# Expert lists of 64 places, two experts on two halves of the array, weights in longer runs

## The chip, the core and the metric

The kernel runs on one core of a Trainium2 chip. Its time is the device time of one execution, in microseconds (us). TensorE (PE) multiplies on a 128 by 128 array; PEld is its weight load. VectorE (DVE), ScalarE (ACT) and GpSimd (POOL) work on elements, SyncE (SP) issues most of the DMA transfers. The granted clock of TensorE has two levels, 2.4 GHz (shown as 1.00) and 1.2 GHz (0.50).

## What is computed

One trunk layer of a diffusion backbone over 128 context and 512 latent tokens, 640 together, of width 1024, all in float32. The change is in its second half, the mixture of experts:

```python
p_grp = softmax(h @ w_router_group + b_router_group)          # 4 groups
p_top, g_idx = top_k(p_grp, 1)
le_sel = expert logits (h @ w_router_expert + b) of that group  # 8 experts
w_top, e_idx = top_k(softmax(le_sel), 2)
gates = w_top / sum(w_top) * p_top, at expert g_idx * 8 + e_idx
hidden = silu(h @ w_exp_gate[e]) * (h @ w_exp_up[e])           # 1024 -> 256, 32 experts
out = sum over e of (hidden * gates[e]) @ w_exp_down[e]        # 256 -> 1024
```

Each token goes to two of 32 experts: 1280 places in all. The kernel computes each expert only for the tokens that chose it.

## The kernel before

The stages run one after the other, each in a block that ends when all engines have: conditioning, a Mamba scan, a DeltaNet scan, their merge (up to about 2150 us), and then the three that matter here.

`route` forms the residual and the normed input h2 of each 128-token tile, stores h2 to `h2d`, computes the logits, picks two experts per token, and counts with small matmuls how many tokens precede each in its expert's list (`places`, `count`). Every expert owns a list of 128 places in `lists`; the tokens past that go to further blocks, at most `NMORE` = 9, whose experts stand in `more` with their number. POOL scatters the token numbers into `lists` with ten indirect transfers (L1716), SP reads them back (L1637), PE turns them (L1703), and column e of `idx` is then the list of expert e. SP also loads the weights of experts 0 and 1 during this stage, and fills `lists` and the further blocks' part of the result buffer `yd` with zeros (L1628, L1630).

`experts` has one turn per expert. POOL copies the expert's column of `idx` (L1928) and gathers the 128 tokens from `h2d` (L1930). PE turns them (8 transposes, L1878), ACT copies them to `xgT`; PE multiplies by the gate and up weights side by side (8 matmuls of 128x512, L1883; each float32 matmul shows as two instructions in the trace); ACT and DVE form silu(gate) times up; PE turns that (L1888), ACT copies it, PE multiplies by the down weights (4 matmuls, L1894); ACT and DVE copy the result out, ACT stores it to `yd` (L2004). PE's program is written so that the gate/up matmul of the next expert stands ahead of the transposes and the down matmul of this one. Weights have four buffers; SP loads expert e + 4 (L1843) when down of e is done. The buffer `wgu` has the gate and the up row of one k side by side, so a load writes 1 KB pieces.

After the loop, a second block runs `further`: every engine reads the number of further blocks from `more`, and for each of them SP loads the expert's weights into buffer 0, then its list, and the other engines do one turn with nothing overlapped; SP waits for the store of the block before it goes on.

`combine` gathers each token's two results from `yd` and ends the layer.

The order on every engine is that of the program text; semaphores join them.

Of the kernel before, what the change touches and what calls it, by code (L numbers as in the profile page):

```python
# [14 lines left out]
P = 128  # L15
SEQ, DEC = 128, 512
NT = (SEQ + DEC) // P
T = NT * P
# [49 lines left out]
NMORE = (2 * T) // (P + 1)  # L68
NPLACE = (NX + NMORE) * P

# [5 lines left out]
def small_constants():  # L76
    row = np.concatenate([np.arange(NX), np.arange(NX) * P, XG - np.arange(XG)])
    end = np.concatenate([np.arange(NMORE), (NX - 1 - np.arange(NX)) * P])
    tok = np.arange(P)[:, None] + P * np.arange(NT)[None, :]
    return np.concatenate([np.broadcast_to(row, (P, row.size)), tok, np.broadcast_to(end, (P, end.size))], 1).astype(np.float32)  # L80
# [40 lines left out]
def build(nc, x_prompt, x_sample, state_gdn, state_ssd, c, c_ctx, w_ada, b_ada, w_in, gdn_conv_w, gdn_conv_b,  # L121
# [32 lines left out]
    with top:  # L154
# [10 lines left out]
        with mix_stack:  # L165
# [27 lines left out]
            with tail:  # L193
                idx = sb("idx", [P, NX], U32, tail)
# [4 lines left out]
                wgu = [sb(f"wgu{n}", [P, KD, 2, FX], F32, tail) for n in range(2)]  # L199
                wdn = [sb(f"wdn{n}", [P, FX // P, D], F32, tail) for n in range(2)]  # L200
                stage(route, bank, C, cols, half, mT, ada, pos, x_prompt, x_sample, w_o, ln1_g, ln1_b, w_router_group,
                      b_router_group, w_router_expert, b_router_expert, h2d, x1d, lists, yd, idx, slots, wts, more, wgu, wdn, w_exp_gate, w_exp_up, w_exp_down)
# [1341 lines left out]
def route(nc, sb, sem, bank, C, cols, half, mT, ada, pos, x_prompt, x_sample, w_o, ln1_g, ln1_b, w_router_group,  # L1544
          b_router_group, w_router_expert, b_router_expert, h2d, x1d, lists, yd, idx, slots, wts, more, wgu, wdn, w_exp_gate, w_exp_up, w_exp_down):

    own = ExitStack()
    with own:
        S = lambda name, shape, dt=F32: sb(name, shape, dt, own)
        NR = XG + NX  # L1550
        wo = S("wo", [P, KD, D])
# [3 lines left out]
        pt = S("rpos", [P, NT - 1, D])  # L1555
# [38 lines left out]
        zero = S("zero", [P, D])  # L1594
        rows_ = S("rows_", [NX, P])
# [9 lines left out]
        zero_ready, yz_out, we_in = sem("r_zero"), sem("r_yz"), sem("r_we")  # L1605
        rows = lambda ap: ap.partition_broadcast(P)
        with nc.Block() as block:
            @block.sync
            def _(sp):
# [18 lines left out]
                sp.dma_start(lists.rearrange("(p n) a -> p (n a)", p=P), zero[:, 0:NPLACE // P]).then_inc(z_out, 16)  # L1628
# [8 lines left out]
                sp.dma_start(rows_[:, :], lists[0:NX * P, :].rearrange("(e n) a -> e (n a)", e=NX)).then_inc(rows_in, 16)  # L1637
                sp.wait_ge(we_in, 96)
# [21 lines left out]
            def _(pe):  # L1660
# [42 lines left out]
                pe.transpose(bank[4][:, 0:NX], rows_[:, :], C(C_ID)[0:NX, 0:NX]).then_inc(rows_turned, 1)  # L1703
# [17 lines left out]
            def _(dve):  # L1721
# [19 lines left out]
                for t in range(NT):  # L1741
                    cond = min(t, 1)
                    if t > 0:
                        dve.wait_ge(pos_in, 16)
                        st.link(TT(out=x[:, t, :], in0=x[:, t, :], in1=pt[:, t - 1, :], op=ALU.add))
                    dve.wait_ge(mixed, t + 1)
# [65 lines left out]
                st.link(TS(out=nmore[:, :], in0=count, scalar1=float(P), scalar2=None, op0=ALU.is_gt))  # L1812
                for b in range(2, T // P):
                    st.link(STT(out=nmore[:, :], in0=count, scalar=float(b * P), in1=nmore[:, :], op0=ALU.is_gt, op1=ALU.add))
# [3 lines left out]
                st.link(STT(out=far[:, :], in0=far[:, :], scalar=float(P), in1=cols[:, S_FAR:S_FAR + NX], op0=ALU.mult, op1=ALU.add))  # L1818
                places = bank[7][:, 0:NT * NX].rearrange("p (t e) -> p t e", e=NX)
                st.link(TS(out=past[:, :, :], in0=places, scalar1=float(P), scalar2=None, op0=ALU.is_ge))  # L1820
# [15 lines left out]
                st.link(dve.tensor_copy(idx[:, :], bank[4][:, 0:NX]))  # L1836
# [9 lines left out]
def experts(nc, sb, sem, bank, C, idx, more, lists, h2d, yd, w_exp_gate, w_exp_up, w_exp_down, wgu, wdn,  # L1846
# [3 lines left out]
    with own:  # L1850
        S = lambda name, shape, dt=F32: sb(name, shape, dt, own)
        NB = 4
        NF = FX // P
        wgu = wgu + [S(f"wgu{n}", [P, KD, 2, FX]) for n in range(2, NB)]
        wdn = wdn + [S(f"wdn{n}", [P, NF, D]) for n in range(2, NB)]
# [3 lines left out]
        eth = S("eth", [P, 2, FX])  # L1859
        eh = S("eh", [P, FX])  # L1860
        hid = S("hid", [P, 2, FX])
# [3 lines left out]
        w_in_ = [sem(f"e_w{n}") for n in range(NB)]  # L1865
# [6 lines left out]

        def load(sp, e, par):
            load_expert(sp, e, wgu[par], wdn[par], w_exp_gate, w_exp_up, w_exp_down, w_in_[par])
# [11 lines left out]
        def turn_h(pe, slot):  # L1886
            for j in range(NF):
                last = pe.transpose(bank[4][:, j * P:(j + 1) * P], hid[:, slot, j:FX:NF], C(C_ID))  # L1888
            return last

        def down(pe, par):
            for h in range(2):
                for j in range(NF):
                    last = pe.matmul(bank[5 + h][:, :], hidT[:, j, :], wdn[par][:, j, h * 512:(h + 1) * 512], start=(j == 0), stop=(j == NF - 1))  # L1894
            return last

        def turns(body):

            def run(eng):
                with eng.Fori(0, NX // NB - 1) as i:  # L1900
                    for par in range(NB):
                        body(i * NB + par, i, par, True, True)
                for par in range(NB):
                    body(NX - NB + par, NX // NB - 1, par, par < NB - 1, par < NB - 2)
            return run

        with nc.Block() as block:
            @block.sync
            def _(sp):
                sp.wait_ge(got[1], 16)  # L1910
                for par in range(2, NB):
                    load(sp, par, par)
# [6 lines left out]
                with sp.Fori(0, NX // NB - 1) as i:  # L1919
# [6 lines left out]
            def _(pool):  # L1926
                def gather(e, par):
                    pool.tensor_copy(idxs[:, par:par + 1], idx[:, bass.ds(e, 1)]).then_inc(idx_ready, 1)  # L1928
                    hold(pool, idx_ready, e + 1)
# [5 lines left out]
                with pool.Fori(0, NX // NB - 1) as i:  # L1935
# [4 lines left out]

            @block.tensor
            def _(pe):
                pe.wait_ge(got[0], 16)
                turn_x(pe, 0).then_inc(x_turned, 1)
                pe.wait_ge(got[1], 16)
                pe.wait_ge(x_kept, 1)
                turn_x(pe, 1).then_inc(x_turned, 1)
                pe.wait_ge(w_in_[0], 48)
                gate_up(pe, 0, 0, bank[2]).then_inc(gu_done, 1)

                def body(e, i, par, one, two):
                    if one:
                        p1, i1 = (par + 1) % NB, i + (par + 1) // NB
                        pe.wait_ge(w_in_[p1], i1 * 48 + 48)
                        pe.wait_ge(x_kept, e + 2)
                        gate_up(pe, p1, p1 % 2, bank[2 + p1 % 2]).then_inc(gu_done, 1)
                    pe.wait_ge(hid_ready, e + 1)
                    turn_h(pe, par % 2).then_inc(ht_turned, 1)
                    if two:
                        p2, i2 = (par + 2) % NB, i + (par + 2) // NB  # L1960
                        pe.wait_ge(got[p2], i2 * 16 + 16)
                        turn_x(pe, p2).then_inc(x_turned, 1)
                    pe.wait_ge(ht_kept, e + 1)
                    pe.wait_ge(y_dve, e + 1)
                    pe.wait_ge(y_act, e + 1)
                    down(pe, par).then_inc(dn_done, 1)
# [4 lines left out]
            def _(act):  # L1971
                act.drain().then_inc(y_act, 1)
                for par in range(2):
                    act.drain().then_inc(w_in_[par], 48)

                def keep_x(e, slot, wait):
                    act.wait_ge(x_turned, e + 1)
                    if wait:
                        act.wait_ge(gu_done, e - 1)
# [4 lines left out]
                def tanh(e, slot):  # L1984
                    act.wait_ge(gu_done, e + 1)
                    act.activation(eth[:, slot, :], bank[2 + slot][:, 0:FX], ACT.Tanh, scale=0.5).then_inc(th_ready, 1)  # L1986

                keep_x(0, 0, False)
                keep_x(1, 1, False)
                tanh(0, 0)  # L1990

                def body(e, i, par, one, two):
                    if one:
                        tanh(e + 1, (par + 1) % 2)
                    act.wait_ge(ht_turned, e + 1)
                    act.copy(hidT[:, :, :], bank[4][:, 0:FX].rearrange("p (j n) -> p j n", n=P)).then_inc(ht_kept, 1)  # L1996
                    if two:
                        keep_x(e + 2, par % 2, True)
                    act.wait_ge(dn_done, e + 1)
# [213 lines left out]
```

## Time and profile before

| | us |
|---|---|
| three runs | 2761.74, 2768.48, 2772.93 |
| median | 2768.48 |
| span of the profiled execution, first to last instruction | 2770.2 |

The page gives no other time of the profiled execution than its span, which lies between the runs.

| stage | us from the span's start |
|---|---|
| route | about 2150 to 2313 |
| experts, loop | 2314 to 2706 |
| combine | 2709 to 2770 |

In the rows, a timeline line has start, duration, engine, line of the kernel, operation and operands; the brackets hold the idle time before it and what ended that. A line of windows has the stretch, its length, busy time (and instructions) of PE, PEld, DVE, ACT and POOL, the granted clock, the busy share of the DMA engines and GB/s.

### The profile page before, as it was taken

The numbers are of one execution on the slowest core, as the hardware profiler recorded it, in microseconds if no ns is written. First come the engines' busy times: TensorE is split into PE (matmuls) and PEld (weight loads), VectorE is DVE, ScalarE is ACT, GpSimd is POOL, SyncE is SP. The second block draws the span as 40 slices with busy tenths as digits, with TensorE's granted clock in tenths as the row PEclk, the third lists the DMA queues.
The fourth block names the chain that finished last, engine by engine and source line by source line (L and its number), as shares of the span: only waits on it lengthen the run. The fifth ranks groups of instructions, "written<-read, shape, count | busy, mean of one in ns | idle before, by whom it ended". The sixth has DMA issues, their size and how long they took to land. (4 is left out here: it accounts for less than half of the span.)

```text
span 2770.2 us, 27695 instructions
## 1 busy us (share of the span) xinstructions
PE 2375.7 (86%) x10019; PEld 1448.7 (52%) x10019; DVE 1082.1 (39%) x1953; ACT 534.0 (19%) x1247; POOL 382.5 (14%) x396
## 2 busy tenths in 40 slices
PE   7788979989897898898898988899999765899990
PEld 1345445454453667577576675755555343444440
DVE  3336466574563454544545535300000371111116
ACT  0112121121211323233232332300000000121111
POOL 0004014041141020110201102000000002000004
PEclk9988999989988999898998998899999877999995
DMA  8321110111001101101101010022130825999963
GB/s 324 127 54 46 46 46 8 38 45 43 33 8 44 31 5 32 32 4 30 34 2 32 4 32 25 22 72 70 44 76 0 318 110 190 375 367 369 366 242 121
DMA packets 228095, 267.76 MB, mean 97 GB/s; under 512 B 11755, under 2 KB 188236, under 8 KB 223948
## 3 DMA queue, kind: packets, MB, share of 16 engines
q1 hardware_dynamic: 214864, 221.24, 24.9%
q10 hardware_dynamic: 6816, 23.85, 2.1%
q0 software_dynamic: 6368, 22.03, 2.1%
q8 instruction: 31, 0.51, 0.1%
q14 instruction: 16, 0.13, 0.0%
HBM read 234.52 MB, written 32.58 MB: 96 GB/s over the span
## 5 line engine op out<-in xcount | busy, mean ns | idle before, releaser
L619 PE MATMUL bank<-hT,shared 128*128 128x512 f32 x512 | 252.9, 629 | 13.1 <-DMA negm<-in_levels_dram 8.2
L1883 PE MATMUL bank<-wgu,xgT 128*128 128x512 f32 x512 | 228.3, 599 | 8.1 <-DMA wdn<-in_w_exp_down_dram 8.1
L1108 PE MATMUL bank<-hT,shared 128*128 128x512 f32 x384 | 176.8, 615 | 9.6 <-DMA shared<-in_w_in_dram 8.0
L1883 PEld LDWEIGHTS bank<-wgu,xgT 128*128 128x128 f32 x512 | 98.6, 193 | 132.5 <-issue 132.5
L965 DVE TENSOR_TENSOR conv<-bank,negm 128x512 f32<-128x512 f32 x144 | 82.2, 599 | 184.6 <-PE bank L632 184.6
L619 PEld LDWEIGHTS bank<-hT,shared 128*128 128x128 f32 x512 | 94.7, 201 | 96.5 <-issue 88.1
L1188 PE MATMUL bank<-shared,hT 128*128 128x512 f32 x320 | 139.9, 592 | 0.0
L632 PE MATMUL bank<-D_,MT 128*128 128x128 f32 x960 | 125.4, 279 | 0.0
L1108 PEld LDWEIGHTS bank<-hT,shared 128*128 128x128 f32 x384 | 74.5, 199 | 97.3 <-issue 86.8
L640 PE MATMUL bank<-DT,conv 128*128 128x128 f32 x960 | 121.6, 275 | 0.0
L1170 PE MATMUL bank<-xT,M 128*128 128x64 f32 x640 | 90.1, 302 | 31.4 <-DVE M L1405 31.4
L1170 PEld LDWEIGHTS bank<-xT,M 128*128 128x128 f32 x640 | 88.2, 218 | 55.0 <-issue 41.9
L1894 PE MATMUL bank<-wdn,hidT 128*128 128x512 f32 x256 | 115.4, 593 | 1.9 <-ACT hidT L1996 1.9
L1535 DVE SCALAR_TENSOR_TENSOR prod<-gth,bank 128x512 f32<-128x512 f32 x16 | 11.0, 687 | 268.3 <-PE bank L1504 268.3
L632 PEld LDWEIGHTS bank<-D_,MT 128*128 128x128 f32 x960 | 114.0, 192 | 2.8
L640 PEld LDWEIGHTS bank<-DT,conv 128*128 128x128 f32 x960 | 114.2, 192 | 0.0
L917 DVE SCALAR_TENSOR_TENSOR conv<-padded,cw,conv 128x644 f32<-128x644 f32 x96 | 110.0, 1145 | 3.4
L1504 PE MATMUL bank<-yT,wm 128*128 128x512 f32 x256 | 111.2, 592 | 0.0
L2018 DVE SCALAR_TENSOR_TENSOR eh<-eth,bank 128x256 f32<-128x256 f32 x32 | 13.5, 421 | 233.2 <-ACT eth L1986 233.2
L1504 PE MATMUL bank<-hT,wm 128*128 128x512 f32 x224 | 97.9, 595 | 6.9 <-DVE prod L1537 6.9
L1188 PEld LDWEIGHTS bank<-shared,hT 128*128 128x128 f32 x320 | 60.8, 190 | 76.5 <-issue 76.5
L393 PE MATMUL bank<-aw,cT 128*2 128x512 f32 x192 | 87.4, 614 | 10.2 <-DMA aw<-in_w_ada_dram 10.2
(364 smaller groups left out, 3708.0 us busy)
## 6 DMA issues: line engine op xcount, KB each, us to landing
wgu<-in_w_exp_gate_dram SPq DMA_DIRECT2D x32, 1024.0 KB, 9.4
wgu<-in_w_exp_up_dram SPq DMA_DIRECT2D x32, 1024.0 KB, 11.8
wdn<-in_w_exp_down_dram SPq DMA_DIRECT2D x32, 1024.0 KB, 13.6
shared<-in_w_in_dram SPq DMA_DIRECT2D x58, 512.0 KB, 6.5
aw<-in_w_ada_dram SPq DMA_DIRECT2D x12, 2048.0 KB, 7.8
yd<-ysb ACTq DMA_DIRECT2D x32, 512.0 KB, 6.9
shared<-in_w_in_dram SPq DMA_DIRECT2D x4, 2048.0 KB, 7.8
wm<-in_w_ssd_out_dram SPq DMA_DIRECT2D x8, 1024.0 KB, 8.9
```

The lines of the kernel that those rows point to most:

```text
L393: last = pe.matmul(bank[2 + n % 2][0:2, :], cT[:, :, k], aw[:, n % NA, k, :], start=(k == 0), stop=(k == KD - 1))
L619: last = pe.matmul(bank[a][:, :], w4[:, n, k, :], hT[:, k, SEQ:T], start=(k == 0), stop=(k == KD - 1), skip_group_check=True)
L632: last = pe.matmul(bank[XB[g]][:, u * P:(u + 1) * P], MT[:, u0 + u, :], D_[:, u0 + u, :], start=True, stop=True)
L640: last = pe.matmul(dtv(g, n)[:, u * P:(u + 1) * P], X[:, u0 + u, :], DT[:, u0 + u, :], start=False, stop=(l == LEVELS - 1), skip_group_che ...
L917: ins = STT(out=conv[:, n, :], in0=padded[:, n, k:k + CW], scalar=cw[:, k, n:n + 1], in1=conv[:, n, :], op0=ALU.mult, op1=ALU.add)
L965: TT(out=X[:, u0:u0 + n, :], in0=bank[XB[g]][:, 0:n * P].rearrange("p (u n) -> p u n", n=P), in1=m, op=ALU.mult).then_inc(s["g_Xkept"], 1)
L1108: pe.matmul(bank[a][:, :], wn(n)[:, k, :], hT[:, k, SEQ:T], start=(k == 0), stop=(k == KD - 1))
L1170: last = pe.matmul(bank[6 + t % 2][:, h * SP_:(h + 1) * SP_], M[:, u % 2, h, :], dtx[:, u % 2, h * SP_:(h + 1) * SP_], start=(d == 0 and h ...
L1188: last = pe.matmul(bank[4 + t % 4][:, :], hT[:, k, t * P:(t + 1) * P], wz[:, k, :], start=(k == 0), stop=(k == KD - 1))
L1504: last = pe.matmul(bank[j][:, :], W(at + k), src[:, k, SEQ:T], start=(k == 0), stop=(k == kk - 1))
L1883: last = pe.matmul(to[:, :], xgT[:, slot, k, :], wgu[par][:, k, :, :].rearrange("p a f -> p (a f)"), start=(k == 0), stop=(k == KD - 1))
L1894: last = pe.matmul(bank[5 + h][:, :], hidT[:, j, :], wdn[par][:, j, h * 512:(h + 1) * 512], start=(j == 0), stop=(j == NF - 1))
```

## The change

Expert lists have 64 places, so that `NMORE` is 19. The loop's turn is a pair of experts: one gather brings the 64 tokens of each, one set of transposes turns them, and the matmuls alternate between the two experts; each has a stationary operand of 64 columns and writes its own half of the rows of a bank. There are two sets of pair buffers; the gate and up weights of pair p + 2 are loaded when gate/up of p is done, the down weights when down of p is done, on semaphores of their own. The gate/up matmul of the next pair now stands behind down of this one. The buffers lie in one tile, `ring`, in which gate and up are apart, 8 KB per partition each. Experts 2 and 3 are loaded at the end of the routing stage, over `wo` and the position table, which live in that part of `ring` until then. The loads of the residual and the row vectors stand at the head of the loop's block, with no wait.

```diff
+SLOT = 64
+NP = NX // 2
-NMORE = (2 * T) // (P + 1)
+NMORE = (2 * T) // (SLOT + 1)
...
+                wgu = [ring[:, n * EW:n * EW + KD * 2 * FX].rearrange("p (a k f) -> p k a f", k=KD, a=2) for n in range(4)]
...
-                sp.dma_start(yd[NX * P:NPLACE, :].rearrange("(b p) n -> p b n", p=P), zero[:, :].unsqueeze(1).broadcast_to([P, NMORE, D])).then_inc(yz_out, 16)
+                sp.dma_start(yd[NX * SLOT:NPLACE, :].rearrange("(p b) (c n) -> p (b c) n", p=SLOT, c=4), zero[0:SLOT, :].unsqueeze(1).broadcast_to([SLOT, NMORE * 4, D // 4])).then_inc(yz_out, 16)
...
+                    if t == NT - 1:
+                        sp.wait_ge(mixed, NT)
+                        sp.wait_ge(pos_used, 1)
+                        for e in range(2, 4):
+                            load_expert(sp, e, wgu[e], wdn[e], w_exp_gate, w_exp_up, w_exp_down, we_in)
...
-                for b in range(2, T // P):
-                    st.link(STT(out=nmore[:, :], in0=count, scalar=float(b * P), in1=nmore[:, :], op0=ALU.is_gt, op1=ALU.add))
+                for b in range(2, T // SLOT):
+                    st.link(STT(out=nmore[:, :], in0=count, scalar=float(b * SLOT), in1=nmore[:, :], op0=ALU.is_gt, op1=ALU.add))
...
-        NB = 4
+        NB = 2
...
+        half_of = lambda a: slice(a * SLOT, (a + 1) * SLOT)
...
-        def gate_up(pe, par, slot, to):
+        def gate_up(pe, slot, sides):
             for k in range(KD):
-                last = pe.matmul(to[:, :], xgT[:, slot, k, :], wgu[par][:, k, :, :].rearrange("p a f -> p (a f)"), start=(k == 0), stop=(k == KD - 1))
+                for a, w in sides:
+                    last = pe.matmul(bank[2 + slot][half_of(a), :], xgT[:, slot, k, half_of(a)], w[:, k, :, :],
+                                     start=(k == 0), stop=(k == KD - 1))
             return last
...
-                        sp.wait_ge(dn_done, i * NB + par + 1)
-                        load(sp, i * NB + par + NB, par)
+                        sp.wait_ge(gu_done, p + 1)
+                        for a in range(2):
+                            sp.dma_start(wgu[2 * par + a][:, :, 0, :], one(w_exp_gate, a)).then_inc(gu_in[par], 16)
+                            sp.dma_start(wgu[2 * par + a][:, :, 1, :], one(w_exp_up, a)).then_inc(gu_in[par], 16)
+                        sp.wait_ge(dn_done, p + 1)
+                        for a in range(2):
+                            sp.dma_start(wdn[2 * par + a], one(w_exp_down, a)).then_inc(dn_in[par], 16)
...
+                def body(p, i, par, one):
+                    pe.wait_ge(x_kept, p + 1)
+                    pe.wait_ge(gu_in[par], i * 64 + 64)
+                    gate_up(pe, par, ((0, wgu[2 * par]), (1, wgu[2 * par + 1]))).then_inc(gu_done, 1)
                     if one:
+                        pe.wait_ge(got[1 - par], (i + par) * 16 + 16)
+                        turn_x(pe, 1 - par).then_inc(x_turned, 1)
+                    pe.wait_ge(hid_ready, p + 1)
+                    turn_h(pe).then_inc(ht_turned, 1)
+                    pe.wait_ge(ht_kept, p + 1)
+                    pe.wait_ge(y_dve, p + 1)
+                    pe.wait_ge(y_act, p + 1)
+                    pe.wait_ge(dn_in[par], i * 32 + 32)
+                    down(pe, ((0, wdn[2 * par]), (1, wdn[2 * par + 1]))).then_inc(dn_done, 1)
```

The further blocks keep their order; they have 64 rows and use one half of the array.

PE, in the experts loop: before, from the first transposes to the first turn of the loop (`xg` the gathered tokens, `hid` the hidden values, `wgu` and `wdn` the weights):

```order
L1878 MATMUL bank<-cst,xg 128x128 x16
L1883 MATMUL bank<-wgu,xgT 128x512 x8
...
L1883 MATMUL bank<-wgu,xgT 128x512 x8
...
L1888 MATMUL bank<-cst,hid 128x128 x2
...
L1878 MATMUL bank<-cst,xg 128x128 x8
L1894 MATMUL bank<-wdn,hidT 128x512 x4
```

and after, from the first transposes to the first turn, which is a pair (`ring` holds the weights):

```order
L1886 MATMUL bank<-cst,xg 128x128 x8
...
L1892 MATMUL bank<-ring,xgT 64x512 x16
...
L1886 MATMUL bank<-cst,xg 128x128 x8
L1898 MATMUL bank<-cst,hid 128x128 x2
...
L1905 MATMUL bank<-ring,hidT 64x512 x8
```

Two gate/up groups stood ahead of the first transposes of `hid`; now one stands there, and the next follows down. A pair has one set of transposes where two experts had two, and the same number of matmuls with 512 columns.

SP, from the end of routing to the loop's first turn: before,

```order
L1637 DMA rows_<-lists 32x128
L1607 UNCONDITIONAL_BRANCH
L1908 UNCONDITIONAL_BRANCH
L1843 DMA wgu<-in_w_exp_gate_dram 128x8x256
L1843 DMA wgu<-in_w_exp_up_dram 128x8x256
L1843 DMA wdn<-in_w_exp_down_dram 128x2048
...
L1914 DMA x<-x1d 128x5x1024
L1916 DMA g<-ada 128x1024 x2
```

and after:

```order
L1854 DMA ring<-in_w_exp_gate_dram 128x2048
L1854 DMA ring<-in_w_exp_up_dram 128x2048
L1854 DMA ring<-in_w_exp_down_dram 128x2048
L1646 DMA rows_<-lists 16x128
L1611 UNCONDITIONAL_BRANCH
L1909 UNCONDITIONAL_BRANCH
L1912 DMA x<-x1d 128x5x1024
L1914 DMA g<-ada 128x1024 x2
```

The loads of experts 2 and 3 moved from the head of the experts block to before the reading of the lists, and the residual moved to its head. A gate or up load has rows of 2048 values in place of eight of 256.

## Rows read from the trace of the kernel before

**Rows 1.** The page: its first line.

```profile
span 2770.2 us, 27695 instructions
```

**Rows 2.** Windows: one stretch of the expert loop.

```profile
2400.00:2500.00 100.00, 100.00 (x301) 50.00 (x300) 13.64 (x27) 19.73 (x44) 9.21 (x16) 1.00 1.02 366
```

**Rows 3.** Timeline: one turn of the expert loop.

```profile
2442.70 3.60 PE L1894 MATMUL bank<-wdn,hidT 128*128 128x512 f32 x8
...
2446.14 7.03 PE L1883 MATMUL bank<-wgu,xgT 128*128 128x512 f32 x16
...
2453.01 0.39 PE L1888 MATMUL bank<-cst,hid 128*128 128x128 f32 x2
...
2453.21 0.39 ACT L1986 ACTIVATE eth<-bank 128x256 f32<-128x256 f32 x1 [6.19 <-PE bank L1883]
2453.24 1.04 PE L1878 MATMUL bank<-cst,xg 128*128 128x128 f32 x8
2453.49 0.37 ACT L1996 COPY hidT<-bank 128x256 f32<-128x256 f32 x1
...
2454.08 0.42 DVE L2020 TENSOR_TENSOR hid<-eh,bank 128x256 f32<-128x256 f32 x1
2454.12 3.60 PE L1894 MATMUL bank<-wdn,hidT 128*128 128x512 f32 x8
```

**Rows 4.** Groups by form, whole run: busy us, mean ns, idle before.

```profile
L1883 PE MATMUL bank<-wgu,xgT 128*128 128x512 f32 x512 | 228.3, 599 | 8.1 <-DMA wdn<-in_w_exp_down_dram 8.1
...
L1894 PE MATMUL bank<-wdn,hidT 128*128 128x512 f32 x256 | 115.4, 593 | 1.9 <-ACT hidT L1996 1.9
```

**Rows 5.** DMA packets of 2202.5:2206.5 and of 2212:2225; windows: one stretch.

```profile
DMA packets 1376, 1.39 MB, mean 348 GB/s; under 512 B 16, under 2 KB 1376, under 8 KB 1376
...
DMA packets 1383, 5.47 MB, mean 421 GB/s; under 512 B 48, under 2 KB 48, under 8 KB 1383
...
2348.00:2358.00 10.00, 10.00 (x32) 5.01 (x31) 1.53 (x3) 2.31 (x5) 1.15 (x2) 1.00 1.03 414
```

**Rows 6.** Windows and timeline: the one stop of the array in the loop.

```profile
2370.00:2372.00 2.00, 0.00 (x0) 0.00 (x0) 0.00 (x0) 0.00 (x0) 0.00 (x0) 0.56 1.01 416
...
2374.70 9.98 PE L1883 MATMUL bank<-wgu,xgT 128*128 128x512 f32 x16 [8.10 <-DMA wdn<-in_w_exp_down_dram]
```

**Rows 7.** Timeline: the head of the expert loop.

```profile
2314.11 0.19 POOL L1928 COPY idxs<-idx 128x1 uint32<-128x1 uint32 x1 [6.60 <-DMA lists<-cols,slots]
...
2319.70 1.97 PE L1878 MATMUL bank<-cst,xg 128*128 128x128 f32 x8 [6.71 <-DMA xg<-h2d,idxs]
...
2321.71 1.07 ACT L1981 COPY xgT<-bank 128x512 f32<-128x512 f32 x2 [41.97 <-PE bank L1878]
...
2324.80 14.43 PE L1883 MATMUL bank<-wgu,xgT 128*128 128x512 f32 x32
...
2332.40 0.38 ACT L1986 ACTIVATE eth<-bank 128x256 f32<-128x256 f32 x1 [6.28 <-PE bank L1883]
```

**Rows 8.** Timeline: the end of the expert loop and the next stage's first gather.

```profile
2698.91 3.70 PE L1894 MATMUL bank<-wdn,hidT 128*128 128x512 f32 x8 [1.40 <-ACT hidT L1996]
...
2702.65 0.69 DVE L2030 COPY ysb<-bank 128x512 f32<-128x512 f32 x1 [4.63 <-PE bank L1894]
2703.43 0.34 ACTq L2004 DMA_DIRECT2D yd<-ysb  x1
2709.08 0.94 POOL L2152 DMA_INDIRECT yg<-yd,slots  x1 [70.12 <-PEq L2119]
```

**Rows 9.** Timeline: the comparisons of the list lengths in routing.

```profile
2289.86 0.64 DVE L1814 SCALAR_TENSOR_TENSOR nmore<-bank,nmore 128x32 f32<-128x32 f32 x3
```

**Rows 10.** Windows: the routing stage behind the last store of h2.

```profile
2270.00:2290.00 20.00, 12.67 (x58) 12.10 (x56) 6.23 (x46) 1.50 (x4) 0.00 (x0) 0.50 0.02 9
```

**Rows 11.** DMA issues: count, KB each, us to landing, of 2154:2200 and of 2260:2771.

```profile
wr<-in_w_router_group_dram SPq DMA_DIRECT2D x1, 16.0 KB, 14.1
...
rows_<-lists SPq DMA_DIRECT2D x1, 16.0 KB, 2.6
```

More of the change, by code:

```diff
@@ L76, in small_constants @@
 def small_constants():
[L77 to L78 removed]
+    row = np.concatenate([np.arange(NX), np.arange(NX) * SLOT, XG - np.arange(XG)])
+    end = np.concatenate([np.arange(NMORE), (NX - 1 - np.arange(NX)) * SLOT])
     tok = np.arange(P)[:, None] + P * np.arange(NT)[None, :]
@@ L1702, in _ @@
                 pe.wait_ge(rows_in, 16)
-                pe.transpose(bank[4][:, 0:NX], rows_[:, :], C(C_ID)[0:NX, 0:NX]).then_inc(rows_turned, 1)
+                pe.transpose(bank[4][:, 0:NP], rows_[:, :], C(C_ID)[0:NP, 0:NP]).then_inc(rows_turned, 1)
             @block.gpsimd
@@ L1864, in experts @@
         idf = S("idf", [P, 1])
-        w_in_ = [sem(f"e_w{n}") for n in range(NB)]
+        gu_in = [sem(f"e_guin{n}") for n in range(NB)]
+        dn_in = [sem(f"e_dnin{n}") for n in range(NB)]
         got = [sem(f"e_got{n}") for n in range(NB)]
@@ L1879, in turn_x, with turn_h, down @@
             return last
-        def gate_up(pe, par, slot, to):
+        def gate_up(pe, slot, sides):
             for k in range(KD):
-                last = pe.matmul(to[:, :], xgT[:, slot, k, :], wgu[par][:, k, :, :].rearrange("p a f -> p (a f)"), start=(k == 0), stop=(k == KD - 1))
+                for a, w in sides:
+                    last = pe.matmul(bank[2 + slot][half_of(a), :], xgT[:, slot, k, half_of(a)], w[:, k, :, :],
+                                     start=(k == 0), stop=(k == KD - 1))
             return last
-        def turn_h(pe, slot):
+        def turn_h(pe):
             for j in range(NF):
-                last = pe.transpose(bank[4][:, j * P:(j + 1) * P], hid[:, slot, j:FX:NF], C(C_ID))
+                last = pe.transpose(bank[4][:, j * P:j * P + P], hid[:, j:FX:NF], C(C_ID))
             return last
-        def down(pe, par):
+        def down(pe, sides):
             for h in range(2):
                 for j in range(NF):
-                    last = pe.matmul(bank[5 + h][:, :], hidT[:, j, :], wdn[par][:, j, h * 512:(h + 1) * 512], start=(j == 0), stop=(j == NF - 1))
-            return last
[L1897 to L1905, printed above, removed]
+                    for a, w in sides:
+                        last = pe.matmul(bank[5 + h][half_of(a), :], hidT[:, j, half_of(a)], w[:, j, h * 512:(h + 1) * 512], start=(j == 0), stop=(j == NF - 1))
+            return last
         with nc.Block() as block:
@@ L1939, in _, with turns, run @@
                         gather(i * NB + par + NB, par)
+            def turns(body):
+                def run(eng):
+                    with eng.Fori(0, NP // NB - 1) as i:
+                        for par in range(NB):
+                            body(i * NB + par, i, par, True)
+                    for par in range(NB):
+                        body(NP - NB + par, NP // NB - 1, par, par < NB - 1)
+                return run
             @block.tensor
@@ L1972, in _, with keep_x @@
                 act.drain().then_inc(y_act, 1)
[L1973 to L1979, printed above, removed]
+                for par in range(NB):
+                    act.drain().then_inc(gu_in[par], 64)
+                    act.drain().then_inc(dn_in[par], 32)
+                for o in y_out:
+                    act.drain().then_inc(o, 16)
+                def keep_x(p, slot):
+                    act.wait_ge(x_turned, p + 1)
                     for h in range(2):
```

170 lines of the change are left out of this document (68 added, 102 removed).

## The prediction

> **What bounds the kernel now.** Read first the span and the table of busy time by stretch, then one turn of the expert loop in the timeline, then the DMA packets. The execution spans 2770.2 us [rows 1]. The change touches only the routing stage and the expert loop, so the question is what 2270 to 2710 us are made of. In the loop the array is busy for all of the 100 us shown, at the full clock, while the DMA engines are in use all the time too, at 366 GB/s [rows 2]. One turn is one expert: its down projection starts at 2442.70, that of the next at 2454.12, so a turn is 11.42 us [rows 3]. It is filled by 16 gate/up matmul instructions (7.03), 2 and 8 transposes and 8 down instructions, 0.43 us for each with 512 columns: 6.85 + 3.43 us, and 1.1 us of transposes. What ACT and DVE do lies beside the next expert's gate/up matmul. 512 gate/up instructions in the whole run are 32 turns of 16: the pass for lists that overflow runs no block [rows 4].
>
> Is DMA the hidden limit? The rate depends on the run: a stretch whose packets average 1.0 KB (the gate and up weights of one expert) moves 348 GB/s, one of 4 KB packets 421, and a mixed stretch of the loop's start 414 [rows 5]. A turn moves 3.15 MB of weights, 0.52 MB of gathered tokens and 0.52 MB of results: 4.19 MB, at 366 GB/s 11.45 us. Array and DMA are level. Only once did DMA end last: the array stood for 8.10 us, its clock fell to the lower level (0.56 in that stretch), and the next gate/up set took 9.98 us instead of 7.03 [rows 6].
>
> The loop's own time: the first index copy is at 2314.11, the first gate/up at 2324.80 [rows 7], the last down ends at 2698.91 + 3.70 = 2702.61 [rows 8]. That is 388.5 us.
>
> **The change part by part.** *Routing.* List lengths are compared with eight multiples of 64 in place of four of 128. One operation after the first is 0.64 / 3 = 0.21 us, there are five more, and they stand before the scatter: +1.1 us [rows 9]. The two experts that are loaded more are 6.3 MB, 15 us at 421 GB/s, issued behind the last store of h2; from 2270 to 2290 the DMA engines are idle (0.02) [rows 10], so they cost nothing; if the list scatter met them, a few us. The zero fill goes out in 1 KB runs (4.98 MB at 348, 14.3 us, for 4.72 at 421, 11.2), the two experts loaded ahead of it in 8 KB runs (2.0 us less): one us on SP's queue, which I cost at nothing, since the DVE's next use of a stored tile is later; at most +1.
>
> *The loop, array side.* A pair needs 32 gate/up instructions and 16 down, each with 64 output rows. What two column halves do together, no row of before shows: every group there has one matmul at a time. Bounds: if the sides follow each other, 13.7 + 6.85 us; if they run together, half, 6.85 + 3.43. The software pipeline is shorter too: the next gate/up stands behind this pair's down, so the chain from gate/up's end to down's start is open. In rows 3 it is 2453.17 to 2454.50 for tanh and the two products, then a transpose (0.39), a copy (0.37) and handoffs: 2.5 us, beside which the next x transposes (1.04) lie. A pair takes 23.1 us without overlap and 13.0 with. I take 13.0, because the array already loads one weight set beside a running matmul (PEld 50.00 inside PE 100.00) [rows 2]; as DMA is at 17.8 (below), anything better than half an overlap gives the same end. The Trainium skill, "TensorEngine Tiling (Array Packing)", Key Properties, says that different tiles can execute weight load and matmul in parallel; by it the pair is at 13.0, and no run here shows it.
>
> *The loop, DMA side.* Weights now land in 8 KB runs, so all the traffic is of the kind that moved 414 to 421 GB/s [rows 5]; I take 412. Per pair 6.29 + 0.52 + 0.52 = 7.34 MB: 17.8 us, where two experts took 22.8. DMA becomes the bound. The order: four experts are already in, so the weight stream starts when the first gate/up set ends and frees its buffer. Until then, from the first index copy: 5.6 us to the first transpose, 3.3 for transposes and copies [rows 7], 2 for the residual and row loads that now start at once and share the engines with the gather, 10.0 for a gate/up set that starts at the lower clock [rows 6]: 20.9 us. Then 14 pairs of weights (88.1 MB), 14 gathers (7.3) and 15 stores (7.9): 103.3 MB, 250.7 us, and 2 to land. The gate/up weights of the last pair are in 5.1 us before the down weights; gate/up from the lower clock 10.0, chain 2.5, down 3.7: 11.1 behind the last landing. Sum 284.7 us, 103.8 less than now. At 421 GB/s it is 109 less. The array waits some 5 us in each pair and may start at the lower clock, 3 us more [rows 6]: 16 of 17.8, still covered.
>
> *The lists that overflow.* Evaluating the reference's router on the inputs that it sets up gives 32 lists of 6 to 96 tokens. None exceeds 128; four exceed 64 (96, 86, 81, 70). So four blocks now run in the pass that was empty, after the loop, one after the other: SP waits for a block's store before it loads the next block's weights into the one buffer. Each block, by its chain:
> - expert number, loop jump: 1.5. From the last store (issued 2703.43, and 2.6 to land as in rows 11) to the next stage's first gather at 2709.08 are 3.0 us with a register load, a skipped pass and two block ends [rows 8, 11]; the bounds are 0.5 and 3.
> - weights, and behind them on the same queue the list: 3.15 MB at 412 is 7.6, and 2.6 to land as the smallest transfers do [rows 11]: 10.2. That a small load waits its turn shows in the 16 KB of router weights, which took 14.1 us behind larger ones.
> - index copy, gather, landing: 2314.11 to 2319.70, 5.6; transposes at the lower clock and copies, 3.1 [rows 7].
> - gate/up, one side alone, 16 instructions: 7.0 at the full clock, 9.98 from a cold start [rows 6]; in the loop's first set, with the array just awake, 7.6 [rows 7]. I take 9.0, as the array stood still for some 20 us.
> - chain 2.5, down 3.7, copy 0.75, store 2.6 [rows 3, 8].
>
> Sum 39 us, four blocks 156. With each part at its lowest row a block is 34; with the lower clock throughout and slow landings 52.
>
> Total: +1.1 − 103.8 + 156 = +53 us. The profiled execution's span of 2770.2 lies 1.7 above the median of the three runs, 2768.5, well inside them; I put the sum on the median: **2822 us**.
>
> **The rivals.**
> *The rate stays that of the loop.* If the steady 366 GB/s [rows 2] is a ceiling of mixed reading and writing and not of array pace, the stream takes 282 us, the loop saves 72 and the time is 2854. For it: the steady turns are the longest evidence. Against it: 414 GB/s over 10 us with gathers and stores in flight [rows 5]. The Trainium skill, "DMA: Bandwidth & Descriptors", Specifications, gives a limit of about 358 GB/s from HBM for a core; by that, an estimate, the stream takes 289 us and the time is about 2861. The trace differs (412 to 421 over many microseconds), and the measurement decides.
>
> *The halves do not overlap.* 16 pairs of 23.1 us, with 10.9 ahead and 3 for the cold start: 384 us, 4.6 saved; with the blocks 2768.5 + 1.1 − 4.6 + 156 = 2921. Against it only that sides alternate in program order and write separate halves of a bank.
>
> *Fewer blocks: faster.* All of the loss is the number of blocks times 39. Three leave +14; from two down the change wins: 2768.5 + 1.1 − 103.8 + 78 = 2744. It would take lists of 70 and 81 tokens to come out at 64 or fewer; float32 logits don't move six tokens, and nothing in the trace of before, whose pass is empty, tells the lengths.
>
> **How the numbers follow.** Forecast 0.66 (its own range 2795 to 2880: blocks of 34 to 45 us, rates of 395 to 421), rate 0.10, no overlap 0.12, fewer blocks 0.05; 0.07 is left for blocks of 26 to 29 us or three of them, where gain and loss meet. Within 0.5% (14 us, about what a measurement of this kernel can tell from no change) 0.06; faster 0.06, the fewer blocks and 0.01 of that rest; slower 0.88, the first three. The range 2785 to 2885 takes in the rate rival and leaves out the no-overlap case and the two at the lower end.
>
> **What would show it.** In the profile after: the loop from the first index copy to the last down about 285 us, in pairs of some 18, DMA near 410 GB/s with packets of 4 KB or more, the array waiting for weights; then four equal pieces of about 39 us, each with one weight load of 3.15 MB, the array idle for 20 us of it; routing 1 us longer; the final stage as before. Wrong would be: more or fewer than four pieces; a piece far from 39; pairs of 23 us with the array never waiting (no overlap); pairs of 20 with DMA at 366.

## The result, and the profile after

The changed kernel takes 2807.19 us (median of three runs, 2803.39 to 2810.99), where the kernel before took 2768.48: a ratio of 1.0139, interval 1.0118 to 1.016. It is 38.7 us slower, on the side and inside the range that were forecast. The loss is the rest of two large terms: the expert loop became 110.8 us shorter, and four blocks of work, 151.8 us, came in behind it.

The page of the profile after gives the span, and for the two matmul lines of the experts the costliest groups (busy us, mean ns of one, then the idle time before and its releaser):

```profile
span 2805.1 us, 27433 instructions
...
L1892 PE MATMUL bank<-ring,xgT 128*64 128x512 f32 x576 | 164.6, 667 | 40.6 <-DMA ring<-in_w_exp_up_dram 35.9
```

The count is the first thing to read. The loop issues 16 pairs of 32 gate/up instructions, 512; the 64 more are four times 16. So four lists overflow, where before none did [rows 4]. The last column names what the array now waits for, the weights.

The head of the loop, from the timeline (start, duration, what ended the wait before), answers to [rows 7]:

```profile
2307.88 0.19 POOL L1933 COPY idxs<-idx 128x1 uint32<-128x1 uint32 x1 [5.50 <-DMA lists<-cols,slots]
...
2317.08 1.97 PE L1886 MATMUL bank<-cst,xg 128*128 128x128 f32 x8 [10.32 <-DMA xg<-h2d,idxs]
...
2320.29 9.25 PE L1892 MATMUL bank<-ring,xgT 128*64 128x512 f32 x32 [1.24 <-ACT xgT L1989]
```

From the first index copy to the first transpose are 9.2 us, before 5.6: the gather now shares the DMA engines with the row and residual loads (in experiment 8, where these wait, it is 5.1).

Two steady pairs on the array, from the timeline of PE, answer to [rows 3]:

```profile
2370.66 1.15 PE L1886 MATMUL bank<-cst,xg 128*128 128x128 f32 x8
2372.11 0.50 PE L1898 MATMUL bank<-cst,hid 128*128 128x128 f32 x2 [0.30 <-DVE hid L2020]
2373.25 3.65 PE L1905 MATMUL bank<-ring,hidT 128*64 128x512 f32 x16 [0.63 <-ACT hidT L2000]
2381.85 9.19 PE L1892 MATMUL bank<-ring,xgT 128*64 128x512 f32 x32 [4.95 <-DMA ring<-in_w_exp_up_dram]
...
2393.63 3.65 PE L1905 MATMUL bank<-ring,hidT 128*64 128x512 f32 x16 [0.69 <-ACT hidT L2000]
2398.26 7.09 PE L1892 MATMUL bank<-ring,xgT 128*64 128x512 f32 x32 [0.97 <-DMA ring<-in_w_exp_up_dram]
...
2416.79 8.78 PE L1892 MATMUL bank<-ring,xgT 128*64 128x512 f32 x32 [5.28 <-DMA ring<-in_w_exp_up_dram]
```

32 gate/up instructions of 64 output rows take 7.09 us, as long as 16 of 128 rows did: the two halves run together. From the gate/up set at 2381.85 to the one at 2416.79 are two pairs in 34.9 us, 17.5 each. Stops of about 5 us and of 0 to 2 us take turns (why, no run asks), and after a long stop the next set takes about 9 us instead of 7.1. The windows (us; busy us of PE, PEld, DVE, ACT, POOL; granted clock; DMA share; GB/s) show that stop, the clock behind it, and a long stretch of the loop:

```profile
2377.00:2381.80 4.80, 0.00 (x0) 0.00 (x0) 0.64 (x1) 0.53 (x1) 0.00 (x0) 0.74 1.01 421
2382.00:2386.00 4.00, 4.00 (x10) 1.09 (x12) 0.00 (x0) 0.00 (x0) 0.00 (x0) 0.50 1.03 430
2386.00:2391.00 5.00, 5.00 (x25) 1.44 (x21) 0.00 (x0) 0.00 (x0) 0.00 (x0) 0.99 1.02 423
2400.00:2500.00 100.00, 75.75 (x332) 28.66 (x330) 8.51 (x17) 13.33 (x29) 6.91 (x12) 0.93 1.02 422
```

Before, the same 100 us had the array busy for all of it and 366 GB/s [rows 2]. Now it is busy for three quarters and the DMA engines move 422. The DMA view of 2350 to 2560 and the waits of the array from 2330 to 2570 (us in total, times, longest) say the same:

```profile
DMA packets 13966, 88.71 MB, mean 422 GB/s; under 512 B 1558, under 2 KB 1558, under 8 KB 4719
```

```profile
PE bank L1892 <- DMA ring<-in_w_exp_up_dram: 35.9, 11, 5.6
```

The bound has moved from the array to the DMA engines. The end of the loop, and one of the four blocks whole (the second), from the timeline:

```profile
2570.76 7.09 PE L1892 MATMUL bank<-ring,xgT 128*64 128x512 f32 x32
...
2580.20 5.35 PE L1905 MATMUL bank<-ring,hidT 128*64 128x512 f32 x16 [0.46 <-ACT hidT L2000]
...
2586.37 0.35 ACTq L2006 DMA_DIRECT2D yd<-ysb  x1
...
2627.46 0.53 SPq L2047 DMA_DIRECT2D yd<-ysb  x1
2631.58 0.35 SPq L1854 DMA_DIRECT2D ring<-in_w_exp_gate_dram  x1
2632.02 0.38 SPq L1854 DMA_DIRECT2D ring<-in_w_exp_up_dram  x1
2632.49 0.38 SPq L1854 DMA_DIRECT2D ring<-in_w_exp_down_dram  x1
2633.08 0.61 SPq L2045 DMA_DIRECT2D idf<-lists  x1
2641.74 0.18 POOL L2052 CAST idxs<-idf 64x1 uint32<-64x1 f32 x1 [38.21 <-DMA idf<-lists]
2642.68 0.92 POOL L2054 DMA_INDIRECT xg<-h2d,idxs  x1 [0.76 <-POOL idxs L2052]
2646.61 1.97 PE L1886 MATMUL bank<-cst,xg 128*128 128x128 f32 x8 [20.03 <-DMA xg<-h2d,idxs]
2649.39 8.53 PE L1892 MATMUL bank<-ring,xgT 128*64 128x512 f32 x16 [0.81 <-ACT xgT L2072]
...
2660.15 3.65 PE L1905 MATMUL bank<-ring,hidT 128*64 128x512 f32 x8 [0.35 <-ACT hidT L2077]
2664.68 0.50 SPq L2047 DMA_DIRECT2D yd<-ysb  x1
...
2743.83 0.94 POOL L2146 DMA_INDIRECT yg<-yd,slots  x1 [25.76 <-DMA xg<-h2d,idxs]
```

From store to store a block is 37.2 us, and in 20.0 of them the array waits for the gather (the bracket at 2646.61), because everything in a block follows from its own list, and nothing of the next block starts before this one's store. The span's difference of 34.9 us adds up so: an earlier start of routing −8.0, routing +1.8, loop −110.8 (2307.88 to 2585.55, 277.7 for 388.5), from the loop's last down to the final stage's first gather +151.8 (158.3 for 6.5 [rows 8]), final stage +0.2. The −8.0 arises in the first 880 us, in stages that the change doesn't touch: a load there (`negm`) is issued at 868.12, before at 876.14. In the seven variants of the changed kernel below it is issued at 865.8 to 871.5, in the variant of the kernel before (experiment 4) at 874.26. So it may be more than chance, and no run shows its cause.

### The profile page after: what moved, and what is told of

Read it like the earlier page. It is cut to its first block and busy times, and to the rows that moved or that the text cites. A ratio compares the mean times of both kernels' runs of the same rounds, so it can differ in the third digit from the quotient of the medians.

```text
span 2805.1 us, 27433 instructions
## 1 busy us (share of the span) xinstructions
PE 2274.7 (81%) x9995; PEld 1366.7 (49%) x9995; DVE 1065.8 (38%) x1922; ACT 504.2 (18%) x1187; POOL 367.8 (13%) x372
## 5 line engine op out<-in xcount | busy, mean ns | idle before, releaser
L1892 PE MATMUL bank<-ring,xgT 128*64 128x512 f32 x576 | 164.6, 667 | 40.6 <-DMA ring<-in_w_exp_up_dram 35.9
L1892 PEld LDWEIGHTS bank<-ring,xgT 128*64 128x64 f32 x576 | 52.7, 154 | 149.8 <-issue 119.7
L1886 PE MATMUL bank<-cst,xg 128*128 128x128 f32 x160 | 27.1, 322 | 91.0 <-DMA xg<-h2d,idxs 91.0
L1386 DVE SCALAR_TENSOR_TENSOR sroom<-spadded,scw,sroom 128x644 f32<-128x644 f32 x96 | 94.5, 985 | 3.4
```

The source lines that it names most:

```text
L1386: ins = STT(out=c3, in0=padded[:, n % 3, k:k + CW], scalar=cw[:, k, n:n + 1], in1=c3, op0=ALU.mult, op1=ALU.add)
L1892: last = pe.matmul(bank[2 + slot][half_of(a), :], xgT[:, slot, k, half_of(a)], w[:, k, :, :], start=(k == 0), stop=(k == KD - 1))
```

## Experiments

**1. The blocks left out.** The theory: blocks and loop are two separate sums, and without the blocks the loop's whole gain stands.

```diff
-            block.sync(further(sp_body))
-            block.gpsimd(further(pool_body))
-            ...
+            block.sync(lambda sp: sp.value_load(more[0:1, NMORE:NMORE + 1], min_val=0, max_val=NMORE))
```

> The pass over the lists that overflow is left out: tokens past the 64th of four lists get zeros. Theory (the loss is four serial blocks, 158.3 us from the loop's last down to the final stage's first gather, where a kernel without blocks has 6.5): the time falls by about 152 us, to some 2655, 111 below the kernel before. Rival (the blocks hide something that would be late anyway, such as the residual load or the result stores): it falls by less than 120, and a new wait stands ahead of the final stage.

Measured: 2660.84 us, ratio to before 0.9631 (0.9611 to 0.965). The end of its loop in the timeline:

```profile
2587.78 0.35 ACTq L2006 DMA_DIRECT2D yd<-ysb  x1
2594.10 0.94 POOL L2142 DMA_INDIRECT yg<-yd,slots  x1 [58.83 <-issue]
```

6.3 us from the last store to the final stage's gather, where the changed kernel has 157.5 (2586.37 to 2743.83): the blocks cost 151.1 us, and the loop beside it is as long as with them (278.6 us from the first index copy to the last store, 278.5). The medians are 146.4 us apart, near the 152 of the theory. The blocks alone turn a kernel 3.7% faster than before into one 1.4% slower. This kernel leaves out the tokens past the 64th place of a list, so it is no candidate.

**2. The list ahead of the weights.** In each block the 256-byte list stands on SP's queue behind 3.15 MB of weights. Is the wait for it the cost?

```diff
-                load_expert(sp, e, wgu[0], wdn[0], w_exp_gate, w_exp_up, w_exp_down, o_w)
                 sp.dma_start(idf[0:H, :], lists[bass.ds(at, H), :]).then_inc(o_idx, 16)
+                load_expert(sp, e, wgu[0], wdn[0], w_exp_gate, w_exp_up, w_exp_down, o_w)
```

> In each further block the list is loaded ahead of the expert's weights instead of behind. Theory (the list waits for 3.15 MB on its queue; gather and transposes could run beside the weights): the list lands some 3 us after its issue, the gate/up matmul starts when the weights have landed, about 10.5 us after the first issue instead of 17.9, four times: 29 us less, about 2778. Rival (the list is late for its own latency, not for the weights ahead of it): no change, 2807.

Measured: 2796.37 us, ratio 1.0118 (1.0099 to 1.0137), an interval that meets that of the changed kernel; the medians are 10.8 us apart. In the trace the stretch behind the loop is 14 us shorter (143.5 for 157.5), half of what was expected. The second block of this run:

```profile
2630.87 0.52 SPq L2044 DMA_DIRECT2D idf<-lists  x1
2631.57 0.45 SPq L1854 DMA_DIRECT2D ring<-in_w_exp_gate_dram  x1
...
2633.20 0.18 POOL L2052 CAST idxs<-idf 64x1 uint32<-64x1 f32 x1 [34.71 <-DMA idf<-lists]
2634.13 0.92 POOL L2054 DMA_INDIRECT xg<-h2d,idxs  x1 [0.76 <-POOL idxs L2052]
2642.46 1.97 PE L1886 MATMUL bank<-cst,xg 128*128 128x128 f32 x8 [16.61 <-DMA xg<-h2d,idxs]
...
2660.54 0.51 SPq L2047 DMA_DIRECT2D yd<-ysb  x1
```

The list is there 2.3 us after its issue, not 8.7. But now the gather runs beside the weights and takes 8.3 us to the first transpose (2634.13 to 2642.46), not 3.9 (2642.68 to 2646.61). The wait went from the list to the gather: a block is 33.8 us for 37.2. Half of the idea fell: of the 7.8 us by which the list was there earlier in the block, 4.4 went to the slower gather.

**3. Two blocks at a time.** If a block is a chain of waits and not of work, two on the two halves should cost little more than one. The further lists are taken in pairs, with the list first:

```diff
-NMORE = (2 * T) // (SLOT + 1)
+NMORE = -(-((2 * T) // (SLOT + 1)) // 2) * 2
...
-                        body(eng, n, n * SLOT + NX * SLOT)
+                        body(eng, n, n * P + NX * SLOT)
...
-                gate_up(pe, 0, ((0, wgu[0]),)).then_inc(o_gu, 1)
+                gate_up(pe, 0, ((0, wgu[0]), (1, wgu[1]))).then_inc(o_gu, 1)
```

> The further blocks are taken two at a time, on the two column halves as in the loop, with the list loaded first. Theory: a piece holds 6.3 MB of weights, gate/up can start after 12.5 us, then 9 + 2.2 + 3.7 + 0.7 and 4 to store and loop, 33 us; two pieces, 66 us for 152: about 2721, below the kernel before by 47. Rival (what a block costs is its weights, so pairing gains only the list's order): two pieces of about 60, 2775.

Measured: 2731.78 us, ratio 0.9886 (0.9868 to 0.9905). It beats both kernels: 33 us below before, 75 below the change as made. The first pair of blocks, and where the second starts:

```profile
2593.76 0.18 POOL L2063 CAST idxs<-idf 128x1 uint32<-128x1 f32 x1 [56.90 <-DMA idf<-lists]
...
2603.83 1.97 PE L1889 MATMUL bank<-cst,xg 128*128 128x128 f32 x8 [17.21 <-DMA xg<-h2d,idxs]
2607.53 9.04 PE L1895 MATMUL bank<-ring,xgT 128*64 128x512 f32 x32 [1.73 <-DMA ring<-in_w_exp_up_dram]
...
2628.80 0.18 POOL L2063 CAST idxs<-idf 128x1 uint32<-128x1 f32 x1 [33.12 <-DMA idf<-lists]
```

Two blocks in 35.0 us, where one took 37.2: twice the lists, and the whole stretch behind the loop is 74.8 us for 157.5. Two things changed at once, and experiment 2 separates them: the list first is worth 13.9 us of that, the pairing the other 68.7. Less the 6.3 us that remain without blocks, two pairs cost 68.5 us, near the 66 of the theory.

**4. The kernel before with 8 KB runs only.** The forecast says that before was bound by its array, so a faster transfer alone must not help it; the rival says that transfers held it back.

```diff
-                wgu = [sb(f"wgu{n}", [P, KD, 2, FX], F32, tail) for n in range(2)]
+                wgu = [sb(f"wgu{n}", [P, 2, KD, FX], F32, tail).rearrange("p a k f -> p k a f") for n in range(2)]
```

(The other two buffers and the matmul's operand change likewise.)

> The kernel before with one part of the change alone: gate and up weights lie apart, so that a load writes 8 KB runs. Theory (the loop of before is bound by the array, DMA is level with it only by coincidence): the steady turn stays 11.4 us, only the one stop of 8 us and its cold restart of 3 may go: 2757 to 2768. Rival (DMA is the bound of the loop before): a turn falls to 4.19 MB at 422 GB/s, 9.9 us, 45 us less: about 2723.

Measured: 2765.68 us, ratio 0.9995 (0.9981 to 1.0009). The same window as in [rows 2]:

```profile
2400.00:2500.00 100.00, 100.00 (x301) 50.05 (x300) 13.81 (x27) 20.77 (x45) 10.35 (x18) 1.00 0.98 368
```

Longer runs, an array as busy as before, and 368 GB/s for 366: the loop before was not held back by its transfers. Whether 366 is a ceiling for such traffic this run can't tell, as the array asks for no more; the 422 GB/s of the changed loop decide that.

**5. All of one side, then all of the other.** This asks whether the halves' overlap comes from sides that alternate.

```diff
-            for k in range(KD):
-                for a, w in sides:
+            for a, w in sides:
+                for k in range(KD):
```

(The down projection's two loops are exchanged likewise.)

> The changed kernel, but PE's program takes all matmuls of one expert of the pair and then all of the other, instead of alternating. Theory (two halves run together only where neighbouring instructions belong to different halves): gate/up of a pair takes about 13.5 us instead of 7.04, down about 5.6 instead of 3.65; a pair is 21.6 us and the array becomes the bound: the loop takes some 360 us for 278, the time about 2889. Rival (the halves have queues of their own and run ahead whatever the order): 2807.

Measured: 2841.56 us, ratio 1.0275 (1.0255 to 1.0295). The array's timeline, and the window:

```profile
2448.28 12.24 PE L1892 MATMUL bank<-ring,xgT 128*64 128x512 f32 x32
2460.45 1.15 PE L1886 MATMUL bank<-cst,xg 128*128 128x128 f32 x8
2461.90 0.50 PE L1898 MATMUL bank<-cst,hid 128*128 128x128 f32 x2 [0.30 <-DVE hid L2020]
2463.04 3.71 PE L1905 MATMUL bank<-ring,hidT 128*64 128x512 f32 x16 [0.63 <-ACT hidT L2000]
```

```profile
2400.00:2500.00 100.00, 94.16 (x318) 35.61 (x316) 8.51 (x17) 13.33 (x29) 6.58 (x12) 1.00 1.01 404
```

Gate/up goes from 7.04 to 12.24 us and the loop from 278.5 to 309.7, and no gate/up set waits for weights any more: the overlap is real, and the order of the instructions makes it. The expectation was too dark: down, whose sides now come four instructions at a time, still takes 3.71. In 12.24 us are 28.5 steps of 0.43; of 32 instructions about three and a half ran beside another. Windows of two steps in the next gate/up set show where, in the instructions that fall into each:

```profile
2470.70:2471.56 0.86, 0.86 (x3) 0.27 (x2) 0.00 (x0) 0.00 (x0) 0.00 (x0) 1.00 1.04 338
...
2472.42:2473.28 0.86, 0.86 (x6) 0.33 (x3) 0.00 (x0) 0.00 (x0) 0.00 (x0) 1.00 0.99 414
```

Six are in such a window at the change of sides, as in all of the changed kernel's gate/up, and three on either side of it. That the array looks some instructions ahead for work of the other half would fit both numbers; no run shows how it does so.

**6. 1 KB runs again.** Only the layout of the gate and up weights in the buffer goes back.

```diff
-                wgu = [ring[...].rearrange("p (a k f) -> p k a f", k=KD, a=2) for n in range(4)]
+                wgu = [ring[...].rearrange("p (k a f) -> p k a f", k=KD, a=2) for n in range(4)]
```

> The changed kernel, but gate and up weights lie side by side again, so that a load writes 1 KB runs. Theory (the loop after is bound by DMA, whose rate falls from 422 to 348 GB/s on the two thirds of the weights that are gate and up): a pair takes 19.5 us for 17.4, 14 pairs 30 us, and the four blocks 1 us each: about 2841. Rival (the array or the chain of waits sets the pair): 2807.

Measured: 2855.77 us, ratio 1.0328 (1.0305 to 1.035). Loop +33 us (30 expected), blocks +6 (163.6 for 157.5). Of the 48.6 us between the medians, 1.3 more are in routing and 3.4 in the stages ahead of it; the rest is the distance of the medians from the profiled executions. Its window and the array's waits:

```profile
2400.00:2500.00 100.00, 70.62 (x298) 25.95 (x294) 7.68 (x15) 11.59 (x25) 5.75 (x10) 0.86 1.06 377
```

```profile
PE bank L1892 <- DMA ring<-in_w_exp_up_dram: 54.3, 12, 8.5
```

In the changed kernel the length of a run is worth 33 us of loop, in the kernel before nothing: an edit pays only at the bound.

**7. Experts 2 and 3 not loaded during routing.** The theory: their load only shortens the head, 5 us. The rival: in a loop bound by DMA every byte counts, 15 us.

```diff
-                        for e in range(2, 4):
-                            load_expert(sp, e, wgu[e], wdn[e], w_exp_gate, w_exp_up, w_exp_down, we_in)
...
+                sp.wait_ge(got[0], 16)
+                for a in range(2):
+                    for c, w in enumerate((w_exp_gate, w_exp_up)):
+                        sp.dma_start(wgu[2 + a][:, :, c, :], w[0, 2 + a]...).then_inc(gu_in[1], 16)
```

> The changed kernel, but experts 2 and 3 are loaded at the head of the expert loop, once the first gather is in, ahead of the residual and the row vectors. Theory (the DMA engines are idle for about 10 us of the loop's head, which takes most of these 6.3 MB, and the first gather is no longer disturbed, 3 us): about +5, 2812. Rival (DMA is the bound, so every byte counts): 15 us, 2822.

Measured: 2827.02 us, ratio 1.0222 (1.02 to 1.0244). In the trace the loop grew by 12.4 us (290.9 to the last store, 278.5), where 6.3 MB at 422 GB/s are 15: the theory's 5 fell, and the rival is nearly right. The medians are 19.8 us apart and the spans of the profiled executions 11.4, as the profiled one was the fastest of its four; the size is known no better than that. The second and the third pair on the array, and the array's waits, to set beside those of the changed kernel:

```profile
2333.51 7.04 PE L1887 MATMUL bank<-ring,xgT 128*64 128x512 f32 x32
...
2364.23 8.45 PE L1887 MATMUL bank<-ring,xgT 128*64 128x512 f32 x32 [17.50 <-DMA ring<-in_w_exp_up_dram]
```

```profile
PE bank L1887 <- DMA ring<-in_w_exp_up_dram: 53.1, 13, 17.5
```

The second pair, whose load was moved, finds its weights in. The delay falls on the third: one stop of 17.5 us is what was added to the waits (53.1 for 35.9). The first transpose came 5.2 us after the index copy instead of 9.2, which gave 4.0 back.

**8. The first pair of blocks loaded at the loop's end.** On top of experiment 3: the first list and its weights are issued as soon as the loop's last pairs free their buffers.

```diff
+                blocks = sp.value_load(more[0:1, NMORE:NMORE + 1], min_val=0, max_val=NMORE // 2)
+                with sp.If(blocks > 0):
+                    sp.dma_start(idf[:, :], lists[NX * SLOT:NX * SLOT + P, :]).then_inc(o_idx, 16)
+                    more_weights(sp, 0, NP - 1)
```

(The residual and row loads also wait for the loop's second gather.)

> As the version with further blocks in pairs, and the first pair's list and weights are loaded at the end of the expert loop into the buffers that are free by then; the residual and row loads wait for the first two gathers. Theory: the first piece needs no weight wait, only index copy, gather and transposes, some 6 us less, and the head of the loop is 3 us shorter: about 9 us below the version with pairs. Rival (weights are still late, as they queue behind the last pair's): no more than 3 us.

Measured: 2730.36 us, ratio 0.9872 (0.9853 to 0.9892), not to be told from experiment 3. The stretch behind the loop is 5.8 us shorter (69.0 for 74.8), the loop 2.4 longer (280.5 for 278.1). So the theory's 6 us at the blocks came, and its 3 at the head did not; the rival's number held, but not its reason, as the first pair of blocks finds its weights in (its gate/up waits 1.16 us, for the copy of xgT). The head's gather, free of the row loads, is 4 us faster (5.1 us from index copy to transpose), and the loop is no shorter for it. Here is a stretch of the head in the changed kernel, and the same in this run:

```profile
2325.00:2329.50 4.50, 4.50 (x23) 1.31 (x19) 0.00 (x0) 0.00 (x0) 0.00 (x0) 1.00 0.06 24
```

```profile
2325.00:2329.50 4.50, 4.32 (x24) 1.81 (x20) 0.76 (x2) 0.52 (x2) 0.00 (x0) 1.00 1.01 411
```

The 4.7 MB of residual and row loads, which had been done by then, now run into the first reloads of weights. The first gate/up set begins 4.4 us earlier after the index copy than in experiment 3, the fourth only 0.8: the bytes that were moved out of the head took back what the gather gave. The last gate/up set and its down also met the lower clock (8.78 and 5.35, in experiment 3 7.09 and 3.65).

## Why the prediction was right, by its steps

*What bounds the loop before.* Right: experiment 4 took the layout alone and moved nothing. Its 366 GB/s were what the array asked for, and close to what such runs allow: with 1 KB runs again the changed loop moved 377 (experiment 6). Array and DMA were level, as the prediction says.

*The array side.* Right: 7.04 to 7.09 us for 32 gate/up instructions and 3.65 for 16 down, the full overlap that no row of before could show. By the Trainium skill, "TensorEngine Tiling (Array Packing)", Key Properties, different tiles can run weight load and matmul in parallel. This trace agrees for matmul: 7.04 us. Experiment 5 adds that it takes an order in which both tiles come within a few instructions (12.24 us where they come sixteen at a time). The rival without overlap would have had gate/up at 13.7.

*The DMA side.* The mechanism was right, the size off by 7.0 us: 277.7 for 284.7. Three terms make it. The head took 21.7, not 20.9: the residual loads beside the gather cost 3.6, not 2, and the first gate/up 9.25, not 10.0. The rate was 418 GB/s from 2330 to 2570, not 412, a choice just below the 414 of [rows 5]: 103.3 MB are then 247.1 us, 3.6 less. The rest, from 2329.54 to 2585.55 less 247.1, is 8.9 us, not the 13.1 of landing and tail: the last gate/up set found its weights in, behind a stop that did not happen, and ran at the full clock (7.09 at 2570.76, no wait before it); only the down set behind it met the lower one (5.35). The tail was put together as if a long stop came last; with long and short stops in turn it was a matter of which fell there. In experiment 8 a stop of 2.9 us did, and that set took 8.78.

The rate rival falls with 422 GB/s over 210 us. The Trainium skill, "DMA: Bandwidth & Descriptors", Specifications, puts a core's limit at about 358 GB/s. The trace differs: this core moved 18% more for those 210 us, and the measurement decides. The Trainium skill, "DMA: Bandwidth & Descriptors", Bandwidth, also has a measured 425 GB/s for a transfer of 16 MB to a core whose neighbour is idle. The 422 of this loop lie close to it.

*The blocks.* Right in number and kind, 151.8 for 156. By part in the second block, forecast in brackets: store, next number and jump 4.1 (2.6 + 1.5); weights and the list behind them 10.2 (10.2); index copy to transpose 4.9 (5.6); transposes and copies 2.8 (3.1); gate/up and chain 10.8 (11.5); down to store 4.5 (4.45). The first block is 41.1 us, 3.9 longer: its down met the lower clock (5.34 for 3.65), its gate/up took 9.88 for 8.53, and a block end stands before it (0.8). Experiment 1 shows that these are the whole loss.

*Routing* was +1.8 for +1.1. The comparisons cost what was forecast (1.77 us for 0.64), but what stands ahead of them was 1.7 longer and the way from the scatter to the index copy 1.1 shorter, terms that the prediction lacks or put at nothing; that the number came near is partly luck. The two early experts cost nothing there: without them (experiment 7) routing was 0.5 longer. Their worth was in the prediction's stream of 14 pairs instead of 15; the theory of experiment 7, that only the head gains by them, went against that sum and was wrong.

*The total* of 2822 was 14.8 too high: −7.0 for the loop, −4.2 for the blocks, +0.7 for routing, and the remaining 4 are untouched stages: they were 8 us shorter in the profiled pair, and the medians, 38.7 us apart where the spans are 34.9, take half of that back. The upper end of the forecast's own range, 2880, is wider than its terms: blocks of 45 us and a rate of 395 give about 2857.

## What to carry to other kernels

Halving the tile let the array do two short lists in the time of one, but it also moved the length from which the exceptional path runs: count from the data how often it runs, and price one turn of it by its chain of waits, not by its work. The serial block here, which waits for its list, its weights, its gather and its store, cost almost the same for two lists as for one, so widen such a block before you reorder it; moving one wait ahead handed more than half of the gain to the next. In a loop bound by DMA a load that is moved has to be paid where it lands, as experiments 7 and 8 did. When a change moves the bound, price every old edit anew: the run length was worth nothing while the array was the bound and 33 us when DMA was.

## What the runs showed of the hardware

Two column halves of the array overlapped fully in this float32 work when their instructions alternated (7.04 us for 32) and nearly so when they came four at a time (3.71 for 16, 3.65 alternating), and for about three and a half instructions when they came sixteen at a time (12.24 for 32). One gather of 64 rows took 3.9 us from issue to first transpose with the weights already in, and 8.3 beside 3 MB of them. After a stop of 5 us the granted clock was 0.50 for the first 4 us of the next gate/up set, the 1.2 GHz level; after the short stops between (1.84 us at most) the sets ran at the full clock, in 7.09, so in this loop the lower clock came with every second pair. The last down set, with the array idle for 1.85 of the 2.35 us ahead of it, took 5.35 for 3.65 at a mean granted clock of 0.68; in experiments 3 and 7 it took 3.65 behind the same wait, so these runs don't settle what decides it.
